# Modulation products in four column strips, state stores gathered at the end, and query projections cut into pieces between attention steps

## What was changed

- Modulation products: a unit is now 2 slices of 128 rows of 2048 columns. Four matmuls of 512 columns each write 2 rows at partitions 0, 32, 64 and 96 of one PSUM bank, and four units accumulate. One copy, four transposes and one addition close 2048 columns. There are 24 units, 4 of them at the start and 5 in each attention tile; a load is 2 MB instead of 1 MB, in two buffers instead of four.
- Query projection: only that of tile 0 stands by itself. That of the next tile is cut into nine pieces in the even fill calls of this tile, into a second `q_a`. The loop over two pairs of tiles is unrolled to four tiles.
- Stores: the last 3 convolution frames and the vector n of all heads are gathered in `keep`, transposed once behind the last head and stored with four DMAs. Before, each head had 4 DMAs for the frames and 2 for n.
- The start: the first norm's sums and diagonals are no longer interleaved with eight groups, but with four units.

```diff
-        q_a = scratch("q_a", [128, T])
+        q_a = [scratch("q_a0", [128, T]), at("q_a1", [128, T], F0 + 4 * T)]
...
-        ada_m = [at(f"ada_m{u}", [128, KD, 256], (YF, R1 + HB_ // 2)[u // 2] + ADB * (u % 2)) for u in range(4)]
+        ada_m = [at(f"ada_m{slot}", [128, 2, 2 * D], (YF, R1 + HB_ // 2)[slot]) for slot in range(2)]
...
+        def ada_unit(t, i):
+            return 5 * t + i // 4 if 1 <= i < 21 and i % 4 == 1 else -4
...
+        def q_part(t, i):
+            return divmod(i // 2, 3) if t < 3 and i % 2 == 0 and i < 18 else (None, None)
...
-            def conv_stores(hd):
-                for i in range(2):
-                    pool.wait_ge(evac_act, hd * 12 + (CREDIT + plan["heads"][2] + 3 * (i + 1)))
-                    for name, c in (("pb_conv", TP), ("sb_conv", UW - 3)):
-                        dst = O[name][0, 0].rearrange("j f -> f j")
-                        f0 = hd * 128 + i * W_B
-                        pool.dma_start(dst[f0:f0 + 128, :], u_in[i][:, c:c + 3]).then_inc(conv_stored, 16)
-                pool.wait_ge(conv_stored, hd * 64 + 64)
-                pool.sem_inc(conv_free, 1)
...
+            pool.wait_ge(keep_read, 1)
+            for i, (name, n) in enumerate((("pb_conv", "pb_n"), ("sb_conv", "sb_n"))):
+                pool.dma_start(O[name][0, 0].rearrange("j (c p) -> (j c) p", p=128), keep_t[24 * i:24 * i + 24, :]).then_inc(state_st, 16)
+                pool.dma_start(O[n][0, 0], keep_t[48 + 4 * i:52 + 4 * i, :]).then_inc(state_st, 16)
...
-            def ada_products(ring, m, half, bank_, copied, loads):
...
-                for k in range(half * KD // 2, (half + 1) * KD // 2):
-                    last = nc.tensor.matmul(psum[0:2, bank_, 0:256], silu_c[:, k], ring[u][:, k, :],
-                                            start=(k == 0), stop=(k == KD - 1))
...
+            def ada_products(part, n, bank_):
+                for k in range(2):
+                    for u in range(4):
+                        last = nc.tensor.matmul(psum[32 * u:32 * u + 2, bank_, 0:512], silu_c[:, 2 * n + k], part[:, k, 512 * u:512 * u + 512],
+                                                start=(n == 0 and k == 0), stop=(n == 3 and k == 1))
+                last.then_inc(ada_done, 1)
...
+            def q_fill(t, i):
+                tt, part = q_part(t, i)
+                if tt is not None:
+                    g0, _, a0, _ = plan["qa"]
+                    project(g0 + t + 1, (g0 + t + 1) % 2, tt, h_hi, h_lo, KD, 0, (evac_act, CREDIT + a0 + 3 * (t + 1) + tt), part)
...
-            with pe.Fori(0, 2) as j:
-                for par in range(2):
-                    t = j * 2 + par
-                    pe.wait_ge(ada_copied, t * 10 + 10)
-                    act_tile("qa", t, (plan["qa"][0] + par) % 2, h)
...
+            act_tile("qa", 0, plan["qa"][0] % 2, h)
+            for t in range(4):
+                def fill(i, t=t):
+                    q_fill(t, i)
+                    ada_fill(t, i)
```

More of the change, by code:

```diff
@@ L135, in build @@
         assert F0 + 12 * T <= 229368, F0
-        ada_row = at("ada_row", [2, 4, 256], F0)
+        ada_row = at("ada_row", [128, 512], F0)
         MX = R1 + 2 * HB_
@@ L194, in build @@
         prm2_in = at("prm2_in", [128, 128], XT + (NBLK + 1) * D * 4 + 512)
-        ADB = KD * 256 * 4
-        ada_s = [at(f"ada_s{u}", [128, KD, 256], YF + ADB * u) for u in range(4)]
-        ada_m = [at(f"ada_m{u}", [128, KD, 256], (YF, R1 + HB_ // 2)[u // 2] + ADB * (u % 2)) for u in range(4)]
+        ADB = 2 * 2 * D * 4
+        ada_s = [at(f"ada_s{n}", [128, 2, 2 * D], (YF, YF + ADB, B0, B0 + ADB)[n]) for n in range(4)]
+        ada_m = [at(f"ada_m{slot}", [128, 2, 2 * D], (YF, R1 + HB_ // 2)[slot]) for slot in range(2)]
         y_out = [at(f"y_out{p}", [128, D], R1 + 4096 * p) for p in range(2)]
@@ L213, in build @@
         mem_in = state("mem_in", [128, H_B, 128])
-        mem_out = state("mem_out", [128, 2, 132])
+        mem_out = state("mem_out", [128, 2, 128])
         cols = state("cols", [128, NBLK + 1, 3, H_B])
         sel = state("sel", [36, H_B, 128])
+        keep = state("keep", [128, 56])
+        keep_t = state("keep_t", [56, 128])
         aend_h = state("aend_h", [128, NBLK + 1])
@@ L253, in build @@
         ada_copied, ada_t = sem("ada_copied"), sem("ada_t")
-        ada_loaded = [sem(f"ada_loaded{i}") for i in range(4)]
+        ada_first = [sem(f"ada_first{n}") for n in range(4)]
+        ada_loaded = [sem(f"ada_loaded{slot}") for slot in range(2)]
         xt_done, xt_act, xt_dve = sem("xt_done"), sem("xt_act"), sem("xt_dve")
@@ L278, in build @@
         cols_t, cols_ok = sem("cols_t"), sem("cols_ok")
-        conv_in, conv_done, conv_stored = sem("conv_in"), sem("conv_done"), sem("conv_stored")
+        conv_in, conv_done = sem("conv_in"), sem("conv_done")
         nm_done, arg_done, exp_done = sem("nm_done"), sem("arg_done"), sem("exp_done")
@@ L287, in build @@
             "ms9", "rt9", "hn_done", "hT_done", "og_done", "oh9", "ol9"))
-        memT_done, memT_read, n_copied, state_st = sem("memT_done"), sem("memT_read"), sem("n_copied"), sem("state_st")
-        mstate_ok, conv_free, state_free = sem("mstate_ok"), sem("conv_free"), sem("state_free")
+        memT_done, memT_read, kept, state_st = sem("memT_done"), sem("memT_read"), sem("kept"), sem("state_st")
+        mstate_ok, state_free, keep_read = sem("mstate_ok"), sem("state_free"), sem("keep_read")
         yt_done, yt_read, y_st = sem("yt_done"), sem("yt_read"), [sem("y_st0"), sem("y_st1")]
@@ L356, in o_slice, with x_bank @@
             return (slice(it, it + 1) if isinstance(it, int) else bass.ds(it, 1)), slice(128 * p, 128 * p + qrows(p))
+        def ada_unit(t, i):
+            return 5 * t + i // 4 if 1 <= i < 21 and i % 4 == 1 else -4
         def one_of(i, first=0):
             return slice(first + i, first + i + 1) if isinstance(i, int) else bass.ds(i + first, 1)
+        def q_part(t, i):
+            return divmod(i // 2, 3) if t < 3 and i % 2 == 0 and i < 18 else (None, None)
+        def x_bank(half, k):
+            return ((0, 1), (2, 6))[half][k % 2]
         def head_cols(c):
@@ L420, in _, with ada_part, ada_load @@
             w_ab = view(I["w_in_ab"][0])
[L421 to L429, removed]
+            def ada_part(n):
+                c, k = (n // 4 % 3) * 2 * D, 2 * (n % 4)
+                return ada[n // 12][:, k:k + 2, c:c + 2 * D]
+            def ada_load(u0, u1):
+                for u in range(u0, u1):
+                    sp.wait_ge(ada_done, u + 3)
+                    sp.dma_start(ada_m[u % 2][:, :, :], ada_part(4 + u)).then_inc(ada_loaded[u % 2], 16)
+            for n in range(4):
+                sp.dma_start(ada_s[n][:, :, :], ada_part(n)).then_inc(ada_first[n], 16)
             for i, c in enumerate((COL_KA, COL_VA)):
                 load(i, i, plain(w_ab, i, slice(c, c + 128), KD))
-            ada_load(ada_s, 0, 1, 0)
             sp.wait_ge(rev_built, 2)
@@ L463, in _ @@
             q_tile(1)
-            ada_load(ada_m, 0, 0, 8)
+            ada_load(0, 2)
             q_tile(2)
-            ada_load(ada_m, 0, 0, 12)
+            ada_load(2, 3)
             q_tile(3)
-            with sp.Fori(1, 3) as q:
-                ada_load(ada_m, 0, q, 12)
-            ada_load(ada_m, 1, 3, 12)
             gates_tile()
-            with sp.Fori(4, 6) as q:
-                ada_load(ada_m, 1, q, 12)
+            ada_load(3, 7)
             head_tile(0, 0)
-            with sp.Fori(6, 9) as q:
-                ada_load(ada_m, 1, q, 12)
-            with sp.Fori(0, H_B - 1) as hd:
+            ada_load(7, 12)
+            head_tile(0, 1)
+            ada_load(12, 17)
+            head_tile(0, 2)
+            ada_load(17, 20)
+            for i in range(3, 5):
+                head_tile(0, i)
+            with sp.Fori(1, H_B - 1) as hd:
                 for i in range(1, 5):
@@ L588, in _ @@
             pool.dma_start(O["sb_m"][0].rearrange("b h -> h b"), row["m"][:, T - 1:T]).then_inc(stored, 16)
-            def conv_stores(hd):
-                for i in range(2):
-                    pool.wait_ge(evac_act, hd * 12 + (CREDIT + plan["heads"][2] + 3 * (i + 1)))
-                    for name, c in (("pb_conv", TP), ("sb_conv", UW - 3)):
-                        dst = O[name][0, 0].rearrange("j f -> f j")
-                        f0 = hd * 128 + i * W_B
-                        pool.dma_start(dst[f0:f0 + 128, :], u_in[i][:, c:c + 3]).then_inc(conv_stored, 16)
-                pool.wait_ge(conv_stored, hd * 64 + 64)
-                pool.sem_inc(conv_free, 1)
-            def state_stores(hd):
-                pool.wait_ge(memT_read, one(hd + 1))
[L602 to L607, removed]
-                pool.sem_inc(state_free, 1)
[L610 to L614, removed]
+            for hd in range(H_B):
+                pool.wait_ge(memT_read, one(hd + 1))
+                for i, name in enumerate(("pb_c", "sb_c")):
```

(153 more changed lines are left out.)

## What the kernel has to compute

```python
mod = silu(c) @ W['w_ada'][i] + W['b_ada'][i]           # c: 2 rows of 1024; w_ada[i]: 1024 x 6144, two layers
sh1, sc1, gt1, sh2, sc2, gt2 = split(mod, 6)
h = rmsnorm(x, g[0]) * (1 + sc1) + sh1                  # before the mixer
qa, ka, va, qkb, vb, ig, fg, og = split(h @ W['w_in_ab'][j], SPLIT_AB)
s = einsum('bqhgd,bkhd->bhgqk', qa, ka) * (d ** -0.5) + bias      # attention A, then softmax with sinks, then @ va
qk_c, conv_new = causal_conv(qkb, conv_buf, w, b)       # conv_new: last 3 frames, an output (pb_conv, sb_conv)
C_new, n_new, m_new = ...                               # memory state, outputs pb_c, pb_n, sb_c, sb_n
```

## Where the time went without the edit

| what | value |
|---|---|
| time of the profiled execution / its span | 3290.27 / 3288.7 us |
| busy, PE (TensorE matmul) | 2953.5 us, 90% |
| busy, DVE (VectorE) | 1243.1 us, 38% |
| busy, ACT (ScalarE) | 1005.3 us, 31% |
| share of PE in the chain that ended last | 85% |
| matmuls of line 786 in the fills (`ada_m`) | 640 records, 150.4 us busy, 379 ns mean |
| DMA packets, of them under 512 B | 279515, 25740 |
| attention A | about 110 to 394 us of the span |
| gates and heads of B | about 394 to 760 us, with the start of the output projection behind them |

### Profiler output for the unedited kernel

The page is one execution under the profiler, slowest core; times in us unless marked ns, Lnnn a source line. Parts: engine busy times, 40 slices in busy tenths (PEclk is TensorE's granted clock), DMA queues, the critical chain, the costliest instruction groups (busy, mean ns, idle before and its releaser), DMA issues.

```text
span 3288.7 us, 51842 instructions
## 1 busy us (share of the span) xinstructions
PE 2953.5 (90%) x18673; PEld 2685.8 (82%) x18673; DVE 1243.1 (38%) x2551; ACT 1005.3 (31%) x1970; POOL 150.0 (5%) x169
## 2 busy tenths in 40 slices
PE   6998989979499999999949988998958999999996
PEld 3644589869499999999947777775858999999996
DVE  3343344432723232322473333344263323232336
ACT  4433333322411212121344444444333111112123
POOL 2000000000200000000020000100020000000000
PEclk9999999979699999999969999998979999999998
DMA  9554334431011111111112111110201111111111
GB/s 299 156 171 145 98 33 32 31 68 46 13 47 50 42 47 40 55 33 58 39 67 67 42 54 48 52 48 20 79 26 32 38 51 39 51 45 45 51 32 66
DMA packets 279515, 201.92 MB, mean 61 GB/s; under 512 B 25740, under 2 KB 270164, under 8 KB 278964
## 3 DMA queue, kind: packets, MB, share of 16 engines
q1 hardware_dynamic: 271748, 166.31, 19.8%
q0 software_dynamic: 7600, 33.43, 2.9%
HBM read 181.49 MB, written 23.44 MB: 62 GB/s over the span
## 4 chain that ended last, share of the span: by engine, by line
PE 85%; DVE 5%; issue 4%; ACT 3%; DVEq 1%; DMA 1%; POOL 0%; SPq 0%; ACTq 0%; POOLq 0%
PE psum L696 24%; PE psum L697 23%; PE psum L698 23%; PE psum L786 5%; PE psum L840 3%; PE psum L865 2%; PE psum L852 2%; DVE x L1673 2%; DVE norm_buf L1630 1%; ACT w_hi L1169 1%; DVE diag L1621 1%; DVEq L1683 1%; PE psum L821 1%; PE psum L754 1%; DVE w_lo L1569 1%
## 5 line engine op out<-in xcount | busy, mean ns | idle before, releaser
L696 PE MATMUL psum<-h_hi,w_hi 128*128 128x352 f32 x3240 | 1078.9, 333 | 57.8 <-issue 16.2
L697 PE MATMUL psum<-h_lo,w_hi 128*128 128x352 f32 x3240 | 1050.4, 324 | 7.2 <-issue 7.2
L698 PE MATMUL psum<-h_hi,w_lo 128*128 128x352 f32 x3240 | 1050.5, 324 | 0.0
L696 PEld LDWEIGHTS psum<-h_hi,w_hi 128*128 128x128 f32 x3240 | 617.2, 190 | 82.7 <-issue 38.4
L697 PEld LDWEIGHTS psum<-h_lo,w_hi 128*128 128x128 f32 x3240 | 618.9, 191 | 10.2 <-issue 10.2
L698 PEld LDWEIGHTS psum<-h_hi,w_lo 128*128 128x128 f32 x3240 | 616.8, 190 | 0.0
L1569 DVE TENSOR_TENSOR w_lo<-w_raw,w_hi 128x1024 fp32r<-128x1024 f32 x231 | 282.4, 1225 | 680.8 <-ACT w_hi L1169 680.8
L1169 ACT ACTIVATE w_hi<-w_raw 128x1024 fp32r<-128x1024 f32 x231 | 242.5, 1053 | 343.4 <-PE psum L698 342.1
L696 PE MATMUL psum<-ff_hi,w_hi 128*128 128x352 f32 x1056 | 341.9, 324 | 3.6 <-DVE w_lo L1569 3.6
L698 PE MATMUL psum<-ff_hi,w_lo 128*128 128x352 f32 x1056 | 341.4, 323 | 0.0
L697 PE MATMUL psum<-ff_lo,w_hi 128*128 128x352 f32 x1056 | 341.4, 323 | 0.0
(11 more groups left out here) (295 smaller groups left out, 3161.4 us busy)
## 6 DMA issues: line engine op xcount, KB each, us to landing
ada_m<-in_w_ada SPq DMA_DIRECT2D x40, 1024.0 KB, 5.2
w_raw<-in_w_ffn_gate SPq DMA_DIRECT2D x88, 192.0 KB
w_raw<-in_w_ffn_up SPq DMA_DIRECT2D x88, 192.0 KB
w_raw<-in_w_ffn_down SPq DMA_DIRECT2D x112, 128.0 KB
w_raw<-in_w_in_c SPq DMA_DIRECT2D x48, 192.0 KB
x<-x_spill POOLq DMA_DIRECT2D x2, 4224.0 KB, 13.3
ada_s<-in_w_ada SPq DMA_DIRECT2D x8, 1024.0 KB, 11.4
w_raw<-in_w_ffn_down SPq DMA_DIRECT2D x128, 64.0 KB
```

Of the source, the lines that this page charges most:

```text
L696: nc.tensor.matmul(out, w_hi[:, slot, k], hi[:, k, c], start=(k == 0), stop=False)
L697: nc.tensor.matmul(out, w_hi[:, slot, k], lo[:, k, c], start=False, stop=False)
L698: last = nc.tensor.matmul(out, w_lo[:, slot, k], hi[:, k, c], start=False, stop=(k == kt - 1))
```

## A guess before measuring

The prediction took TensorE to bound attention A; 66 (products) + 10 (waiting) - 6 (unrolled code) + 8 (start) + 8 (heads) made some 86 us less, taken as 80: 3211 us, 8 times in 10 between 3165 and 3252.

## On the chip

New time over old: 0.954, so faster.

The changed kernel took 3143.69 us (median of four runs, 3134.95 to 3147.5); the kernel before, in all four of its runs up to then, 3292.67 us. The ratio is 0.954 with a 95% interval of 0.9513 to 0.9567: 149 us less.

A forecast was written before the change was run, and what follows sets the result against it.

The forecast's parts named there:

- TensorE bounded a tile of attention A: Attention A: TensorE is busy 65.2 of 68 us in one tile, so what leaves it comes off the end.
- the size of the overlap: Modulation products in attention A: 9 of a unit's 16 records count, 4.0 us a unit, 80 us for 20 units instead of 146.
- 66 us saved: Modulation products in attention A: 80 halves at 146 us become 20 units at 80 us.
- 106 us for a full overlap: Modulation products in attention A: four strips overlapping in full would make some 40 us, 106 less; no chance given.
- the rule: Neighbouring matmuls on separate array parts: the second record of one runs beside the first of the next; 9 of 16 count.
- the projections are moved, not removed: Query projections in attention A: their work stays on TensorE when cut into pieces; only 10 us less waiting was estimated.
- waiting for VectorE and ScalarE for the last tile only: Last tile of attention A: without projection pieces it may wait for VectorE and ScalarE; no size of its own.
- The 10 us that it set down for less waiting: Attention A: pieces in every second call and two products fewer to drain at a tile's start, 10 us less.
- less 6 for unrolled code: Attention A: unrolled code may take back 5 to 8 us; 6 in the sum.
- 8 us forecast and 7.8 in the traces: Start of the kernel: the 10.46 us and like pieces shrink, 8 us less.
- 8 us forecast for the small stores: Heads: DMA engines 40% busy, put down to small stores; TensorE's unexplained waits, 10.4 us for one line, may shrink: 8 less.
- a sum of 86: Whole kernel: 66 + 10 - 6 + 8 + 8, some 86 us less, of which 80 was taken.

## Review

### Why the prediction was wrong

The prediction gave 80 us less; 149 us less were measured. The main cause is that the modulation products (`silu(c)` times `w_ada`) run in four column strips of TensorE's array at the same time. Half a group of 256 columns took 1.82 us; a unit with four times the columns takes 1.83 us, and TensorE's busy time for these products in attention A fell from 150.4 to 42.9 us. With the strips alone undone, at the same loads, columns and records, a unit took 6.87 us, attention A 287.7 us (285.8 before the change) and the kernel 3238.1 us, 94 us more.

- The direction was right: TensorE bounded a tile of attention A, two of its eight heads (busy 65.2 of 68 us), and what left it there came off the end, until another chain bounded the tile.
- The step that failed was the size of the overlap. One matmul leaves two records. The prediction took 0.63 us for four records of scores (queries times keys) and 0.59 us for eight of values (probabilities times values) as "partly overlapped", 2.8 and 5.2 records' time, made of it a rule that the second record of one matmul runs beside the first of the next, and reckoned 4.0 us for a unit of 16 records: 66 us saved, with 106 us for a full overlap named but not used in the sum. TensorE's time for the products in fact fell by 107.5 us. The short groups contain a fixed cost beside the overlap. From 6.87 us one after the other and 1.83 us in four strips, a record of 512 columns costs 0.42 us ((6.87 - 1.83) / 12) and a unit 0.15 us beside that. With full overlap in two halves and a fixed 0.2 us for a group, an estimate, the scores come out at 0.63 us as well. One duration cannot tell the two readings apart, but two sizes can, and the trace before had both (its order of time in the first tile, start and duration first):

```profile
124.27 0.49 PE L840 MATMUL psum<-k_a,q_a 64*128 64x128 f32 x4 [0.75 <-ACT q_a L1227]
...
128.24 0.70 PE L840 MATMUL psum<-k_a,q_a 64*128 64x256 f32 x4
```

  128 more columns in each of the four records cost 0.21 us. The 1.82 us of eight records in a row make 0.11 us for 128 columns of one record, so about two of four count; the rule would have asked for three, 0.34 us.
- When the order of the matmuls was turned, so that neighbours shared a strip, the kernel stayed at 3145.3 us and a unit at 1.85 us, where the rule asked for 3.5 us or more. The rule is refuted, not only its number. The Trainium skill, "TensorEngine Tiling (Array Packing)", section "Tiling Modes", says that tiles of the array work independently and that changing the mode drains the engine; this case agrees with the first (6.87 against 1.83 us, a factor of 3.75), and the fixed 0.15 us of a unit fits the second without showing it.
- The second step that failed was "the projections are moved, not removed": the prediction did not ask what bounds a tile once the strips have emptied TensorE. A tile's steps take 43.3 to 43.7 us with nine pieces of a projection in them and 42.7 us without: the chain from the scores over VectorE and ScalarE to the transposes sets them, and the pieces lie in waits of TensorE. With the projections whole again the kernel took 3175.9 us, 32 us more, and attention A 221.1 us instead of 187.9. The prediction had named waiting for VectorE and ScalarE for the last tile only; it was the bound of all four. The 10 us that it set down for less waiting, less 6 for unrolled code, were worked out from no row; they stand against these 33, and no row separates what the code cost.
- The two steps hang together. With whole projections the strips took 65 us off attention A, not the 101 by which TensorE's busy time for the products fell there (150.4 to 49.4 us), since it then stood idle for 12 of the 43 us of a tile's steps; the pieces fill that time and bring the other 33. That the 65 are near the 66 of the forecast is chance. At the 4.0 us that the forecast gave a unit, TensorE would have had some 49 us of work in a tile (38.4 us and five times 2.2, an estimate) and would have bounded it, and the pieces would have been moved only.
- At the start the number was right, 8 us forecast and 7.8 in the traces, and the reason only in part. The modulation products there, 19.2 us of the chain before, left it altogether, and 5.8 us of GpSimd and 6.1 us of VectorE for the norm took places in it that they did not have. No run undid this part alone.
- In the heads of the matrix memory the reason was right as far as it was tried, and its size too small: 8 us forecast for the small stores. With the stores head by head again the kernel took 3161.6 us, 18 us more, the share of the DMA engines that the weight loads hold went from 11.5 to 38.1%, and unexplained waits came back. The traces show 34.6 us less for this stage; by the runs about half of that is the stores, and the rest is not settled.
- By stage, the traces lost 155.7 us against a sum of 86 (the forecast took 80 of it): 97.9 against 70 in attention A, 34.6 against 8 in the heads, 7.8 against 8 at the start, and 15.4 against nothing in the rest, whose code is the same. So the strips and the pieces are 28 of the missing 70 us, the heads 27, of which the stores explain about 10, and 15 stay open. The runs that undo one part each must not be added up: 94 us for the strips and 32 for the pieces make 126 in a stage that lost 98, since the pieces bring their 32 only where the strips run.

### What to carry to other kernels

Where the overlap of small matmuls is in question, take the same group at two sizes from the trace and use the slope; the duration of one short group mixes overlap with a fixed cost. When a change empties the engine that bounds a stage, work out what bounds it next before pricing the other parts of the change: work that is only moved can become free. Parts that are undone one at a time need not add up, where one of them gains only beside another. Stores of a few bytes for each partition can slow other transfers far beyond their own bytes; gather them and transpose once.

### What the runs showed of the hardware that was not expected

- Four column strips gave 3.75 of 4, with float32 operands and only two columns of weights in each strip, and the order of the instructions within a group of 16 records made no difference beyond 0.02 us.
- In the last tile of attention A, which has no projection pieces, TensorE was busy for 32.8 of 42.7 us and its granted clock averaged 0.84, where the tiles with pieces, busy for 38 of 43.5 us, had 1.00. Parts of it ran at the lower level, 1.2 GHz: the unit at 274.66 us took 3.36 us instead of 1.83, at a granted clock of 0.55 in the stretch around it. With whole projections the steps of a tile had 0.88 and the projection between them 1.00. So here the tiles whose waits were filled kept the higher clock; no run tried it alone.

```profile
274.66 3.36 PE psum L786 x16
278.39 0.63 PE psum L840 x4
279.02 0.59 PE psum L865 x8
279.98 1.94 issue
281.92 0.42 PE psum L852 x2
282.36 0.39 ACT probs_t L1263
282.89 0.66 PE psum L865 x8
283.92 1.83 PE psum L786 x16
```

- 640 packets more (1296 against 656 on the queue of GpSimd's stores), at the same 0.88 MB, more than tripled the time that 18224 other packets held the DMA engines. The Trainium skill, "DMA: Bandwidth & Descriptors", section "Specifications", says that a transfer below 512 B is done as read, modify and write; that small stores are dear this case shows, by which way it does not.
